# Seven cache compression parts computed by pairs of neighbouring outputs

### What is the reference?

```python
# raw rows: 1024 cached rows per request, read from 8 pages of 128 rows
# out[n] = gelu(sum over the 32 rows of block n of (row + pe_cmp) @ w_cmp1) @ w_cmp2,   n = 0 .. 62
# block n covers rows 16 n .. 16 n + 31, so it is two halves of 16 rows:
#   pre[n] = A_n @ W0 + A_(n+1) @ W1        (A_n: rows 16 n .. 16 n + 15; W0, W1: halves of w_cmp1)
```

### What was edited?

Parts 1 to 7 compute the outputs in pairs, one even and one odd. With E the even half-blocks (A_0, A_2, ...) and O the odd ones (A_1, A_3, ...):

- even outputs: E_i @ W0 + O_i @ W1 = O_i @ (W0 + W1) + (E_i - O_i) @ W0
- odd outputs: O_i @ W0 + E_(i+1) @ W1 = O_i @ (W0 + W1) + (E_(i+1) - O_i) @ W1

So a part is three sets of 8 products of 128 columns: the shared set goes to slot 2 of the PSUM bank, the others to slots 0 and 1. GpSimd makes the weight sums W0 + W1 (`weight_sums`). VectorE makes the differences of each request pair (`fold`): E_(i+1) - O_i into a new tile, E_i - O_i in place over E. ScalarE copies the 384 columns from PSUM (`taps`), GpSimd adds the shared slot to the other two (`add_taps`), and ScalarE applies gelu to the even and the odd outputs. The store of `F` is issued earlier, since one of the new tiles lies where `Fsb` was.

```diff
+            def weight_sums():                                   # GpSimd
+
+                for c, w, landed in ((0, w1_0, comp_in), (1, w1_1, comp1_in)):
+                    e.wait_ge(landed, 16)
+                    e.tensor_tensor(w1_sum[:, c], w[:, 0:8, :], w[:, 8:16, :], ALU.add).then_inc(w1_summed, 1)
+
+            def add_taps(p):
+
+                e.wait_ge(taps_copied, p)
+                e.tensor_tensor(taps[:, 0:2, :], taps[:, 0:2, :], taps[:, 2:3, :].broadcast_to([P, 2, P]), ALU.add
+                                ).then_inc(taps_added, 1)
...
                 if n > 0:
                     e.wait_ge(ssum_ready, n)
+                else:
+                    weight_sums()
                 sum_squares(n)
+                if n == 0:
+                    for p in range(1, 6):
+                        add_taps(p)
                 if n < 3:
                     e.wait_ge(mods_ready, n + 1)
                     modulate_samples(n)
+                if n == 0:
+                    for p in range(6, 8):
+                        add_taps(p)
...
                 e.wait_ge(pre_ready, p + 1)                       # ScalarE, cache_hidden(p)
-                pre = PS[:, 4 + p % 2, 1:257].rearrange("p (g b n) -> p g b n", g=2, b=2)
-                for g in range(2):
-                    ins = e.activation(hid[:, c, g, :, 0:NC], pre[:, g, :, 0:NC],
+                if p == 0:
...
+                e.wait_ge(hid_ready, p)
+                e.activation(taps[:, :, :].rearrange("p s n -> p (s n)"), PS[:, 4 + p % 2, 0:3 * P], ACT.Copy
+                             ).then_inc(taps_copied, 1)
+                e.wait_ge(taps_added, p)
+                for odd in range(2):
+                    n = 32 - odd
+                    ins = e.activation(hid[:, c, :, :, odd:odd + 2 * n - 1:2].rearrange("p g b n -> p (g b) n"),
+                                       taps[:, odd, :].rearrange("p (x n) -> p x n", x=4)[:, :, 0:n],
                                        ACT.Gelu_apprx_tanh, bias=peb[:, c:c + 1])
                 ins.then_inc(hid_ready, 1)
...
+            def fold(t):                                          # VectorE
+
+                if t == 0:
+                    e.wait_ge(ch_in[0], 16 * NPG)
+                    e.wait_ge(ch_second_in, 16 * NPG)
+                elif t == 2:
+                    e.wait_ge(ch_in[0], 16 * 3 * NPG)
+                else:
+                    e.wait_ge(ch_in[1], 16 * (t + 1) * NPG)
+                if t == 3:
+                    e.wait_ge(bias_out, 16)
+                rows, after = cache_rows(t), next_rows(t)
+                if t == 0:
...
+                else:
+                    x = rows[:, :, :, :, :, :].rearrange("p j l c g (n a) -> p (j l c) g n a", a=2)
+                    y = after[:, :, :, :, :, :].rearrange("p j l c g n -> p (j l c) g n")
+                    page = 16
+                last = 15 * page
+                e.tensor_tensor(y[:, :, :, 0:3], x[:, :, :, 1:4, 0], x[:, :, :, 0:3, 1], ALU.subtract)
+                e.tensor_tensor(y[:, 0:last, :, 3], x[:, page:16 * page, :, 0, 0], x[:, 0:last, :, 3, 1], ALU.subtract)
+                e.tensor_tensor(y[:, last:16 * page, :, 3], x[:, last:16 * page, :, 3, 0],
+                                x[:, last:16 * page, :, 3, 1], ALU.subtract).then_inc(next_made, 1)
+                e.wait_ge(next_made, t + 1)
+                e.tensor_tensor(x[:, :, :, :, 0], x[:, :, :, :, 0], x[:, :, :, :, 1], ALU.subtract).then_inc(folded, 1)
...
                 inv_root(n)                                       # VectorE, norm(0)
+                if n == 0:
+                    fold(2)
+                    e.wait_ge(pre_ready, 4)
+                    e.wait_ge(spread_ready, 1)
                 for k in range(KD if n == 0 else 3):
                     scaled(k)
                 if n == 0:
                     cache_keys(0)
+                    fold(3)
                     cache_keys(1)
                     lo(0)
                     lo(1)
...
+            fold(0)                                               # VectorE, at the start
             position_bias()
+            fold(1)
...
-            def compress(p, products=range(16)):                  # TensorE
+            def compress(p, products=range(24)):
...
                 if products[0] == 0:
-                    e.wait_ge(comp_in, 16)
-                    e.wait_ge(ch_in[t % 2], 16 * NPG * (t + 1) if t % 2 == 0 else 16 * 2 * NPG * (t // 2 + 1))
+                    e.wait_ge(w1_summed, c + 1)
+                    e.wait_ge(folded, t + 1)
                     if p >= 2:
                         e.wait_ge(hid_ready, p - 1)
+                w1 = (w1_0, w1_1)[c]
                 for x in products:
-                    m, lp = divmod(x, 8)
-                    ins = mm(PS[:, 4 + p % 2, 1 - m:257 - m].rearrange("p (g j n) -> p g j n", g=2, n=8),
-                             (w1_0, w1_1)[c][:, 8 * m + lp, :],
-                             cache_rows(t)[:, :, lp, c, :, :].rearrange("p j g n -> p g j n"),
-                             start=(x == 0), stop=(x == 15), skip_group_check=True)
-                if products[-1] == 15:
+                    kind, lp = divmod(x, 8)
+                    rows = cache_rows(t)[:, :, lp, c, :, :]
+                    w, moving, slot = ((w1_sum[:, c, lp, :], rows[:, :, :, 1:8:2], 2),
+                                       (w1[:, lp, :], rows[:, :, :, 0:8:2], 0),
+                                       (w1[:, 8 + lp, :], next_rows(t)[:, :, lp, c, :, :], 1))[kind]
+                    ins = mm(PS[:, 4 + p % 2, P * slot:P * slot + P].rearrange("p (g j n) -> p g j n", g=2, n=4),
+                             w, moving.rearrange("p j g n -> p g j n"),
+                             start=(x == 0), stop=(x == 23), skip_group_check=True)
+                if products[-1] == 23:
                     ins.then_inc(pre_ready, 1)
```

More of the change, by code:

```diff
@@ L205, in build @@
         ch_1 = sb(s0, "ch_1", [P, 2 * NPG, 8, 2, 2, 8])
-        sb(s0, "unused_0", [P, 768])
+        taps = sb(s0, "taps", [P, 3, P])
+        sb(s0, "unused_0", [P, 384])
         w1_0 = sb(s0, "w1_0", [P, 16, P])
-        sb(s0, "unused_3", [P, 2304])
+        next_2 = sb(s0, "next_2", [P, 2 * NPG, 8, 2, 2, 4])
+        sb(s0, "unused_3", [P, 256])
         oneh = sb(s0, "oneh", [33, LA + LW])
         Fsb = sb(s0, "Fsb", [NH, LA + LW])
-        sb(s0, "unused_1", [P, 176])
+        cs = sb(s0, "cs", [P, KD, NMOD])
+        relx = sb(s0, "relx", [33, NH])
+        sb(s0, "unused_1", [P, 96])
         ch_0 = sb(s0, "ch_0", [P, 2 * NPG, 8, 2, 2, 8])
         sb(s0, "in_use_x", [P, KD * T])
-        cs = sb(s0, "cs", [P, KD, NMOD])
         part0 = sb(s0, "part0", [P, 512])
-        relx = sb(s0, "relx", [33, NH])
-        sb(s0, "unused_2", [P, 1456])
+        w1_sum = sb(s0, "w1_sum", [P, 2, 8, P])
         hank = sb(s0, "hank", [P, NH, 512])
@@ L220, in build @@
         s0.close()
+        s1 = ExitStack()
+        sb(s1, "in_use_w", [P, 17408])
+        next_3 = sb(s1, "next_3", [P, 2 * NPG, 8, 2, 2, 4])
+        sb(s1, "in_use_c", [P, 5568])
+        next_1 = sb(s1, "next_1", [P, 2 * NPG, 8, 2, 2, 4])
+        s1.close()
         st0 = ExitStack()
@@ L351, in cache_rows, with next_rows @@
             return ch_0 if t % 2 else ch_1
+        def next_rows(t):
+            return (next_2, next_1, next_2, next_3)[t]
         def sum_bank(n):
@@ L486, in build @@
         hid_ready = sem("hid_ready")
+        w1_summed = sem("w1_summed")
+        next_made = sem("next_made")
+        folded = sem("folded")
+        taps_copied = sem("taps_copied")
+        taps_added = sem("taps_added")
         cmp_ready = sem("cmp_ready")
@@ L723, in _ @@
             pages(1)
+            e.wait_ge(f_copied, 4)
+            e.dma_start(d["F"], Fsb[:, :]).then_inc(bias_out, 16)
             e.wait_ge(pre_ready, 2)
@@ L731, in _ @@
             first_raw(3)
-            e.wait_ge(f_copied, 4)
-            e.dma_start(d["F"], Fsb[:, :]).then_inc(bias_out, 16)
             e.wait_ge(bias_out, 16)
@@ L1002, in cache_hidden @@
                 e.wait_ge(pre_ready, p + 1)
-                pre = PS[:, 4 + p % 2, 1:257].rearrange("p (g b n) -> p g b n", g=2, b=2)
-                for g in range(2):
-                    ins = e.activation(hid[:, c, g, :, 0:NC], pre[:, g, :, 0:NC],
+                if p == 0:
+                    pre = PS[:, 4, 1:257].rearrange("p (g b n) -> p g b n", g=2, b=2)
+                    for g in range(2):
+                        ins = e.activation(hid[:, c, g, :, 0:NC], pre[:, g, :, 0:NC],
+                                           ACT.Gelu_apprx_tanh, bias=peb[:, c:c + 1])
+                    ins.then_inc(hid_ready, 1)
+                    return
+                e.wait_ge(hid_ready, p)
[6 more added lines that the diff above has]
+                                       taps[:, odd, :].rearrange("p (x n) -> p x n", x=4)[:, :, 0:n],
                                        ACT.Gelu_apprx_tanh, bias=peb[:, c:c + 1])
```

(24 more changed lines are left out.)

### Where does the old version spend its time?

How to read it: one execution, slowest core, us unless ns; L and a number is a source line. 1 busy time by engine, 2 the same in 40 slices (tenths; PEclk the granted TensorE clock), 3 DMA queues, 4 the chain that set the end, 5 groups by cost and what they waited for, 6 DMA issues and landing times.

```text
span 1344.0 us, 26256 instructions
## 1 busy us (share of the span) xinstructions
PE 1319.2 (98%) x10344; PEld 1222.6 (91%) x10344; DVE 783.1 (58%) x1635; ACT 550.9 (41%) x1085; POOL 118.1 (9%) x134
## 2 busy tenths in 40 slices
PE   7999999999999999999999999999999999999996
PEld 5789888999999989999898687899899999999996
DVE  1238786789622254446456645554599888973333
ACT  1145454556511242222236455532566555651211
POOL 3010000000011120000003110033300000001110
PEclk9999999999999999999999999999999999999998
DMA  9932877322344346354572220073122223323331
GB/s 345 330 132 64 282 255 252 115 101 95 115 153 152 93 163 200 111 185 132 162 249 80 94 95 17 25 219 110 45 93 95 95 95 102 118 80 93 89 86 66
DMA packets 97712, 180.84 MB, mean 135 GB/s; under 512 B 13973, under 2 KB 47381, under 8 KB 96446
## 3 DMA queue, kind: packets, MB, share of 16 engines
q1 hardware_dynamic: 88678, 163.81, 37.8%
q10 hardware_dynamic: 8920, 15.46, 3.2%
HBM read 173.11 MB, written 10.28 MB: 136 GB/s over the span
## 4 chain that ended last, share of the span: by engine, by line
PE 93%; DVE 3%; DMA 1%; ACT 1%; SPq 1%; issue 1%; POOL 0%; POOLq 0%; DVEq 0%; ACTq 0%
PE PS L2233 35%; PE PS L2309 32%; PE PS L2589 7%; PE PS L2119 4%; PE PS L2265 3%; PE PS L2182 2%; PE PS L2603 2%; PE PS L2615 2%; PE PS L2631 2%; PE PS L2137 1%; DVE wl L1452 1%; PE PS L2530 1%; PE PS L2201 1%; DMA ch<-in_cmp_pages 0%; PE PS L2497 0%
## 5 line engine op out<-in xcount | busy, mean ns | idle before, releaser
L2309 PE MATMUL PS<-X,wh 128*128 128x272 f32 x2240 | 428.2, 290 | 0.5 <-issue 0.4
L2309 PEld LDWEIGHTS PS<-X,wh 128*128 128x128 f32 x2240 | 352.0, 188 | 15.4 <-issue 11.8
L2309 PE MATMUL PS<-X,wl 128*128 128x272 f32 x1120 | 324.2, 289 | 0.0
L1452 DVE TENSOR_TENSOR wl<-raw,wh 128x1024 fp32r<-128x1024 f32 (+3 forms) x131 | 137.8, 1053 | 253.1 <-ACT wh L1015 252.9
L1015 ACT ACTIVATE wh<-raw 128x1024 fp32r<-128x1024 f32 (+3 forms) x129 | 113.3, 879 | 362.9 <-PE PS L2233 338.6
L2309 PEld LDWEIGHTS PS<-X,wl 128*128 128x128 f32 x1120 | 210.6, 188 | 0.0
L2233 PE MATMUL PS<-hl,wh 128*128 128x272 f32 x704 | 145.2, 288 | 0.0
L1078 ACT ACTIVATE wh<-S 128x512 fp32r<-128x512 f32 x160 | 100.5, 628 | 63.2 <-DVE S L1568 33.6
L1549 DVE TENSOR_TENSOR wl<-S,wh 128x512 fp32r<-128x512 f32 x160 | 109.9, 687 | 26.9 <-ACT wh L1078 26.6
L2233 PEld LDWEIGHTS PS<-hl,wh 128*128 128x128 f32 x704 | 110.5, 189 | 0.0
L2233 PE MATMUL PS<-X,wh 128*128 128x272 f32 x544 | 107.4, 288 | 0.0
(11 more groups left out here) (333 smaller groups left out, 2267.3 us busy)
## 6 DMA issues: line engine op xcount, KB each, us to landing
raw<-in_w_gu SPq DMA_DIRECT2D x88, 512.0 KB, 4.2
ada<-in_w_ada SPq DMA_DIRECT2D x24, 1024.0 KB, 5.4
raw<-in_w_in SPq DMA_DIRECT2D x39, 512.0 KB, 4.7
raw<-in_w_dn SPq DMA_DIRECT2D x32, 384.0 KB, 3.2
raw<-in_w_dn SPq DMA_DIRECT2D x32, 320.0 KB, 2.9
ada<-in_w_ada ACTq DMA_DIRECT2D x8, 1024.0 KB, 14.2
ch<-in_cmp_pages SPq DMA_DIRECT2D x56, 128.0 KB, 7.2
kv<-in_sel_pages SPq DMA_DIRECT2D x112, 64.0 KB, 2.0
```

The costliest lines, as they stand in the source:

```text
L1452: e.tensor_tensor(wl[:, u % SPLITS, 0:n, :], raw[:, u % RAWS, 0:n, :], f(wh[:, u % SPLITS, 0:n, :]), ALU.subtract).then_inc(lo_ready, 1)
L2309: ins = mm(triple(i, PASS_BANK[j]), w[:, k, :], X[:, s, part, k, :], start=(j in (A11, A12, S1) and k == 0 and w is wh_ and part == 0), st ...
```

### How fast was the old version?

| quantity | value |
|---|---|
| median of three runs | 1344.75 us |
| the profiled execution's span | 1344.0 us |
| TensorE matmul, busy | 1319.2 us, 98% of the span |
| VectorE busy | 783.1 us, 58% |
| ScalarE busy | 550.9 us, 41% |
| GpSimd busy | 118.1 us, 9% |
| share of `compress` (L2119) in the chain that ended last | 4% |
| share of TensorE as a whole in that chain | 93% |

### What did the forecast say?

The prediction took TensorE, 98% busy, to bound the kernel, so prologue savings pass to the end. Savings of 1.8 + 1.5 + 1.5 + 3.6 = 8.4 us, less 1.4, gave 1337.7 us, range 1333.5 to 1343.

### What happened to the run time?

The kernel now needs 0.56% more time.

The changed kernel takes 1353.56 us (median of six runs, 1352.62 to 1356.51) against 1346.25 us for the kernel before on the same chip: a ratio of 1.0056, 95% interval 1.004 to 1.0072. It is slower, by about 7 us. The profiled execution has a span of 1350.8 us, 6.8 us more than before.

A forecast was written before the change was run, and what follows sets the result against it.

The forecast's parts named there:

- A narrow part costs 5.3 us instead of 7.11: Prologue, compression parts on TensorE: 48 products of half width at full clock, saving 1.8 us per part.
- the sum: Prologue savings: 1.8 (part 2) + 1.5 + 1.5 + 3.6 (parts 6 and 7) = 8.4 us, before the deduction.
- Part 1's saving goes into a wait for modulation weights: After part 1: the first modulation product already waits 0.38 us for its weights, so part 1 brings no gain.
- For t = 1 the fold ends about when TensorE arrives: Ahead of part 2: a VectorE fold of 4.7 us between landing and product, ending about as TensorE gets there.
- For t = 3 the pages take 12.7 us from the end of part 3 and the fold 4.7 us, 17.4 together: Ahead of part 6: 17.4 us against 15.4 TensorE would need, so parts 4 and 5 bring 1.5 us, not 3.6.
- For t = 2 the fold ends about when TensorE arrives: Ahead of part 4: the VectorE fold of 4.7 us was expected to end about when TensorE gets there.
- 1.4 us off for late folds and the clock after a stall: Prologue: a deduction of 1.4 us from the 8.4 us of savings, for late folds and slow clock after stalls.
- The slow stretch of part 3 stays: First half of part 3: clock stays at 0.69, so that part saves 1.5 us instead of 1.8.
- The strongest way to the other side: Prologue: all three folds several us late, TensorE idling to half clock each time, about 1349 us; slower given 0.06.

### Why was the prediction wrong?

The prediction was 1337.7 us, some 7 us faster; the kernel became slower by 7 us. The eight parts of the compression are counted from 0, and t = 0 to 3 are the pairs of requests whose rows feed parts 2t and 2t + 1; a fold is the set of VectorE subtractions that makes the differences of one pair; a wide part is the old one, 16 products of 256 columns without a fold, and a narrow part the new one, 24 of 128. **The main cause, shown by leaving the folds out:** each request pair's rows have to pass a VectorE stage of 5.5 to 7.1 us between the landing of the last page and the first product, and the pages of t = 1 and t = 3 land just when TensorE wants them. With the folds of t = 1 to 3 left out and all else kept, the kernel took 1338.92 us, a ratio of 0.9947 to the kernel before, where the change has 1.0056; with t = 1 and t = 3 alone put back on the wide products, without folds, it took 1346.86 us, ratio 0.9999.

How close the landing was can be read in the trace of the kernel before, from the issue of the last page of t = 1 and of t = 3 (count, ns, start in us) and its time to landing in us:

```profile
L707 SPq DMA_DIRECT2D ch<-in_cmp_pages x1: 337/337/337, 17.4 to 17.4; - x1
DMA to landing us min/median/max: 15.3/15.3/15.3
...
L707 SPq DMA_DIRECT2D ch<-in_cmp_pages x1: 333/333/333, 63.3 to 63.3; - x1
DMA to landing us min/median/max: 6.5/6.5/6.5
```

So the last page of t = 1 landed at 32.7 us, 0.3 us ahead of part 2 at 32.99, and that of t = 3 at 69.8 us, 2.9 us ahead of part 6 at 72.73. A fold of 5.5 us or more fits into neither.

Point by point:

- *A narrow part costs 5.3 us instead of 7.11.* Nearly right: 5.55 us at full clock. It was taken from the half width and from part 0, and all of parts 4, 5 and 7 ran so. Without the folds of t = 1 to 3 the first SwiGLU started 10.2 us earlier than in the kernel before (80.03 against 90.24 us), where the sum had 8.4; some 1.6 of it is the slow stretch of part 3 that did not come back. So the products were worth what the sum gave them, and the folds lost it.
- *Part 1's saving goes into a wait for modulation weights.* Right: the wait of the weight load grew from 0.38 to 1.97 us and the product itself began at 32.11 us instead of 31.93, so nothing of the 1.5 us saved was left.
- *For t = 1 the fold ends about when TensorE arrives.* **This is the step that failed first.** The pages of t = 1 landed at 32.95 us, and TensorE came at 33.2: the fold ran 32.95 to 40.07 us, and TensorE stood for 7.00 us. The prediction had no row for the landing and gave this fold no wait. The kernel before began part 2 at 32.99 us without a visible wait, which proves only that the pages were there by then; they had landed 0.3 us earlier. Without a fold TensorE still waited 0.95 us for them.
- *For t = 3 the pages take 12.7 us from the end of part 3 and the fold 4.7 us, 17.4 together.* Both terms were too small: 15.8 us (58.10 to 73.89) and 5.7 us, 21.5 together, where the old order needed 18.9 from that point to part 6. In the kernel before, the pages took 15.9 us as well (53.85 to 69.8); 12.7 was an estimate where the trace had the landing. A saving of 1.5 us was forecast for parts 4 and 5; there it became a loss of 2.7 us. Without folds, part 6 began without a wait at 65.59 us, 15.8 us after the end of part 3, so the pages were in time; but the last was issued at 60.1 us and took 5.4 us to land, which leaves under 0.2 us of slack, none to hide a fold in.
- *For t = 2 the fold ends about when TensorE arrives.* Right in the change (59.49 against 59.95 us), but only since the first hole had held TensorE back. With t = 1 and t = 3 wide and t = 2 still folded, part 4 waited 3.04 us. With t = 1 alone wide it did not wait: parts 2 and 3 ran slowly there and TensorE came at 58.33 us, 9.2 us after the pages.
- *1.4 us off for late folds and the clock after a stall.* Far too little: part 2 came to 7.39 us instead of 5.55 and part 6 to 8.27 instead of 5.76, because the granted clock stood at half for 3.8 us after the first hole and for 5.2 us after the second. The holes themselves, 12.8 us, are far beyond the term.
- *The slow stretch of part 3 stays.* Wrong, and in the kernel's favour: part 3 ran at full clock and took 5.48 us where it had taken 8.70. It ran at full clock without the folds too, and with wide products in the kernel with t = 1 and t = 3 wide (3.56 us for its first 16 matmuls), but not with t = 1 alone wide (5.25 us). So the width alone does not decide it, and what does stays open.
- *The strongest way to the other side*: all three folds late, with the clock falling each time, 1349 us. That is what happened, with two folds instead of three, and the time went past it to 1353.56. The mechanism was named and given too little chance (slower: 0.06).

What stays open: behind the prologue the profiled executions needed 1253.8 us before and 1254.2 us after (span less the start of the SwiGLU), 1254.7 us with t = 1 wide and with both wide, but 1257.6 us without folds and 1258.0 us with t = 3 alone wide. An early start of the SwiGLU does not explain it: with both wide it started at 90.42 us, with t = 3 alone wide at 91.16. It is one profile of each, and the ten runs with t = 3 alone wide spread from 1346.36 to 1354.24 us. In that profile two waits of TensorE for split weights, between 400 and 700 us, came to 2.7 us, where the change has 0.8 and the kernel before 1.3; the rest is not explained. No run folds page by page as the pages land, or asks for the pages earlier, so whether the narrow products can be had without the holes is not shown.

### What carries over to other kernels?

A transformation of loaded data that makes the consumer cheaper lies in series with the load: its price is its whole length behind the last byte, unless the trace shows the data resting in memory for that long before it is used. A consumer that starts without a wait does not show that: here the data had landed 0.3 us before. Look for the landing itself, the issue of the last transfer plus its time to landing, and do not set a fold against the average pace of the queue. And a hole in TensorE's work is paid twice here: 7.0 and 5.8 us of waiting, and then 1.8 and 2.5 us more for the part that follows, which begins at half clock.

### What did the runs show of the hardware?

VectorE and GpSimd slowed each other. The subtraction of 480 elements took 1.06 us with GpSimd idle (t = 2) and 2.17 us beside GpSimd's additions (t = 1); those took 2.91 and 1.52 us, where the same additions took 1.33 and 0.73 us alone. In the kernel without the later folds, a subtraction of 16 elements stretched to 2.35 us and ended with GpSimd's sum of 1024, where it took 0.17 us otherwise:

```profile
16.85 2.35 DVE L1534 TENSOR_TENSOR next<-ch 128x16 f32<-128x16 f32 x1
```

```profile
16.42 2.73 POOL L939 TENSOR_TENSOR w_sum<-w 128x1024 f32<-128x1024 f32 x1 [6.61 <-DMA w<-in_w]
```

The fold of t = 1 took about 1.7 us longer than that of t = 2 (7.1 against 5.45), and the two subtractions that waited beside GpSimd make up 1.6 of it (2.17 against 1.06 and 0.75 against 0.22). The Trainium skill, "SBUF — State Buffer", section "Who interferes with whom", says that a VectorE instruction with two inputs in SBUF contends with a GpSimd instruction that reads SBUF; these rows agree, though no run moved the GpSimd work away to test it.

The pattern of the subtraction also went with its price: with GpSimd idle, 1536 elements in runs of three took 2.04 us and 480 single elements 1.06 us, where scaling by elements from 1024 contiguous ones (1.18 us) gives 1.77 and 0.55. The 2048 elements at every second place took 2.29 us, no more than scaling gives (2.36). The prediction scaled so and got 4.7 us for a fold that took 5.45 us undisturbed.
